# Three transformer-like layers in one fp32 kernel: mixers re-ordered, six raw and five hi/lo slots, MLP loops written out

## What was changed

The rings are resized in the same memory. The convolution's taps and the scans of the RG-LRU are spread over several units, the gelu uses tanh with one VectorE instruction fewer, the copies of turned queries, keys and inputs go to ScalarE, S5 scans four state tiles with one instruction, the attention's scores, softmax and gates move by a slot, the second norm is prepared part by part under the output projection, the SwiGLU adds into the residual stream directly, the last norm works by token tile, and the MLP's loop of two is written out.

```diff
-RAW_SLOTS, RING, AHEAD = 8, 4, 3
+RAW_SLOTS, RING, AHEAD = 6, 5, 3
...
-            with e.loop(2, **MLP_STRIDE) as g:
-                mlp_group(e, w_mlp1[layer], w_mlp2[layer], g + 1)
+            for g in (1, 2):
+                mlp_group(e, w_mlp1[layer], w_mlp2[layer], g)
...
# ScalarE: turned chunks that need no split
+                elif to[0] in ("plain", "halves"):
+                    self.eng.wait_ge(sems["turned"], T.at("turned"))
+                    if to[0] == "plain":
+                        a = nc.scalar.activation(to[1], turn_ps[:], ACT.Copy)
...
# VectorE: gelu, taps, scans
-                        ins = nc.vector.tensor_scalar(tmp[:], tmp[:], GELU_3, GELU_1, ALU.mult, ALU.add)
...
-                        nc.vector.tensor_tensor(tmp[:], tmp[:], stg[:], ALU.mult).then_inc(sems["gelu_b"], 1)
+                        nc.vector.scalar_tensor_tensor(tmp[:], tmp[:], GELU_1 / GELU_3, stg[:], ALU.add, ALU.mult
+                                                       ).then_inc(sems["gelu_b"], 1)
...
-                    return self.causal_conv(to[1])
+                    return self.conv_tap(to[1], 0)
...
-                        if j == at + 2 and prev and prev.to[0] in ("conv", "lru"):
-                            self.split_conv(prev.to[1])
+                        if prev and prev.to[0] == "conv" and j in (at + 1, at + 2):
+                            self.conv_tap(prev.to[1], j - at)
+                        if prev and (prev.to[0], j) in (("conv", at + 3), ("lru", at + 2)):
+                            self.split_conv(prev.to)
+                        if prev and prev.to[0] == "lru" and j in (1, 2):
+                            self.lru_scan(prev.to[1] // 4, j - 1)
...
-                            self.lru_scan(lru)
+                            self.lru_drive(lru)
...
+            def lru_scan(self, q, half):
+
+                self.eng.wait_ge(sems["lru_driven"], q + 1)
+                for k in (2 * half, 2 * half + 1):
...
# S5
-                    for j in range(4):
-                        t = 4 * g + j
-                        a = nc.vector.tensor_tensor_scan(dst[:, j], decay2[:, t:t + 1].to_broadcast([P, HALF]),
-                                                         src[:, j], 0.0, ALU.mult, ALU.add)
+                    src, dst, by = (ap.rearrange("p j n -> p (j n)") for ap in (src, dst, decays[:]))
+                    a = nc.vector.tensor_tensor_scan(dst, by, src, 0.0, ALU.mult, ALU.add)
...
-                k = item_step(slot, GLU - 1)
+                k = item_step(slot, GLU - 2)
                 if k is not None:
                     self.item_scores(k)
...
# the end
-                e.chunk("set" if lead else "add", (w_down2, g * KT, n * CH), x=HT, dst=acc_cols(n), n=n, units=2 * hidden, ss=False,
-                        prev=prev if n == 0 else None, more=n < NCH - 1, final=last)
+                e.chunk("into", (w_down2, g * KT, n * CH), x=HT, dst=x_cols(n), n=n, units=2 * hidden, ss=False,
+                        prev=prev if n == 0 else None, final=last, tail=last and n == NCH - 1)
...
+                    nc.scalar.activation(stg[:, m], xres[:, m, 3 * CH:4 * CH], ACT.Square, accum_out=st(SSX + 4 * m + 3)
+                                         ).then_inc(sems["squared"], 1)
+                    T.add("squared")
+                    self.tile_root(m)
```

More of the change, by code:

```diff
@@ L75 @@
     "raw5": "the same for slot 5",
-    "raw6": "the same for slot 6",
-    "raw7": "the same for slot 7",
     "stored": "a piece of the output is in DRAM",
     "rows_ready": "dt's rows stand beside the other parameters' rows",
-    "eps_ready": "eps_col is written",
+    "eps_ready": "eps_col and guard are written",
     "params_turned": "the parameters are turned in PSUM",
@@ L93 @@
     "split_hi": "scalar: the hi part of turned features is written",
-    "split_done": "vector: their lo part too, the turned PSUM is free",
+    "split_done": "vector: their lo part too (or scalar: they are copied), the turned PSUM is free",
     "squared": "scalar: sums of squares of a chunk, or of a token tile of it, are written, tmp is free",
@@ L102 @@
     "x_ready": "vector: a chunk of the residual stream (of a token tile, in a lead with a norm) is up to date",
[L103 to L106, removed]
+    "out_ready_dve": "vector: a chunk of the last two of a token tile is normed",
+    "out_ready_act": "scalar: a chunk of the first two",
+    "gelu_a": "scalar: the square, and then the tanh, of a gelu",
+    "gelu_b": "vector: the tanh's argument",
     "lam_dot": "vector: the dot products of lambda's vectors",
@@ L134 @@
     "lru_root": "scalar: sqrt(1 - a^2)",
+    "lru_driven": "vector: sqrt(1 - a^2) times the gated input of a part",
     "lru_scanned": "vector: the scan of a part",
@@ L153 @@
     "rot_stored": "a group's rotations are",
-    "b_zeroed": "gpsimd: b_w is zero",
+    "b_zeroed": "gpsimd: b_w and decays are zero",
+    "decayed": "scalar: a group's decays are in decays, zero at each state's first place",
     "b_loaded": "a group's B is back in SBUF (64 a group)",
@@ L167 @@
     "y_square": "scalar: the square of a part of y",
-    "y_scaled": "vector: the argument of its gelu's sigmoid",
-    "y_sigmoid": "scalar: the sigmoid",
-    "y_gelu": "vector: gelu of a part of y",
+    "y_scaled": "vector: the argument of its gelu's tanh",
+    "y_tanh": "scalar: the tanh",
+    "y_gelu": "vector: twice gelu of a part of y",
     "y_hi": "scalar: the hi part of two tiles of it",
     "y_lo": "vector: the lo part",
-    "gate_ready": "scalar: the glu's gate of two tiles",
-    "z_ready": "vector: times gelu(y)",
+    "gate_ready": "scalar: the tanh of the glu's gate, of two tiles",
+    "z_ready": "vector: four times the gate times gelu(y)",
     "z_hi": "scalar: the hi part of two tiles of that",
@@ L306, in build @@
         rots = [at("rot0", 144, [2, 4, HALF]), at("rot1", 148, [2, 4, HALF])]
-        t_1, t_2, g_re, g_im = (at(n, 152 + 2 * j, [4, HALF]) for j, n in enumerate(("t_1", "t_2", "g_re", "g_im")))
+        s5_v = at("s5_v", 152, [4, 4 * HALF])
+        h_re, t_1, t_2, g_re = (s5_v[:, j].rearrange("p (j n) -> p j n", j=4) for j in range(4))
+        g_im, h_im = at("g_im", 187.5, [4, HALF])[:], at("h_im", 189.5, [4, HALF])[:]
+        decays = at("decays", 200, [4, HALF])
         b_w, c_w = at("b_w", 177, [4, 4, P]), at("c_w", 185, [5, P])
-        states = [at("h_re", 187.5, [4, HALF]), at("h_im", 189.5, [4, HALF])]
+        states = [h_re, h_im]
         glu_z = [at("glu_z0", 192, [4, SEQ]), at("glu_z1", 196, [4, SEQ])]
@@ L402, in build, with turn_slot @@
             setup = chunk = gates = s5_params = glu = final = mix_at = heads_at = prepare = split_window = nothing
-            def turn_slot(self, prev, units):
-                return (4 if prev.kind in ("gelu", "rope") else min(3, units - 2)) if prev else -1
+            def turn_slot(self, prev, units, kind):
+                if prev is None:
+                    return -1
+                if prev.to[0] == "conv":
+                    return 2
+                return 4 if prev.kind == "rope" or prev.kind == "gelu" == kind else min(3, units - 2)
             def lead_psum(self, k):
@@ L412, in lead_psum, with late_psum @@
                 return [ps[:, h, 0:SEQ].rearrange("p (k s) -> p k s", s=P) for h in range(2)]
-            def late_psum(self, p):
-                return [ps.rearrange("p (k s) -> p k s", s=SEQ)
-                        for ps in ((pair[1], misc_ps)[p - 2][:, 0], (pair[1], misc_ps)[p - 2][:, 1])]
+            def late_psum(self, p, plain=False):
+                if plain and p == 2:
+                    return [turn_ps[:, 2 * h:2 * h + 2] for h in range(2)]
+                ps = (pair[1], misc_ps, None, pair[1])[p] if plain else (pair[1], misc_ps)[p - 2]
+                return [ps[:, h].rearrange("p (k s) -> p k s", s=SEQ) for h in range(2)]
             HALF = {"psum_free_act": "half_free_act", "psum_free_dve": "half_free_dve"}
@@ L569, in glu @@
                     for k in range(4):
-                        self.unit(w_glu[:, KU * k:KU * k + KU, half * CH:half * CH + CH])
+                        t = KU * Y_ORDER[k]
+                        self.unit(w_glu[:, t:t + KU, half * CH:half * CH + CH])
                         self.mix_at(GLU + 4 * half + k)
@@ L697, in chunk @@
                       more=False, final=False, gate=None, lru=None, constant=False, slot=None, slot1=None, prep=None, bank=0,
-                      stage=None, tail=False, **_):
+                      stage=None, tail=False, parts=(), xlead=None, **_):
                 T, ps = self.T, pair[bank]
                 T.add("pe", units)
-                if lead:
+                if lead and lead.kind != "plain":
                     if lead.kind == "post":
@@ L708, in chunk @@
                 else:
-                    at = self.turn_slot(prev, units)
-                    for j in range(units - AHEAD if tail else units):
```

(87 more changed lines are left out.)

272 lines of the change are left out of this document (144 added, 128 removed).

## The computation

```python
def first_block(x, ...):                     # layers 0 and 1
    for layer in range(2):
        h = rmsnorm(x, pre_mix_g[layer])
        mix = even_mixer(h, ...) if layer == 0 else rglru_mixer(h, ...)
        x = x + rmsnorm(mix, post_mix_g[layer])
        f = sq_relu_mlp(rmsnorm(x, pre_mlp_g[layer]), mlp_w1[layer], mlp_w2[layer])
        x = x + rmsnorm(f, post_mlp_g[layer])

def rglru_mixer(h, w_in, conv_w, conv_b, gate_w, gate_b, lru_lambda, w_out):
    y_branch, x_branch = split(h @ w_in)
    xc = causal_depthwise_conv(x_branch, conv_w, conv_b)          # 4 taps
    r, i = sigmoid(gates of xc)
    log_a = -8 * r * softplus(-lru_lambda)
    u = sqrt(-expm1(2 * log_a)) * (i * xc)
    hs = scan(a = exp(log_a), u)                                   # over the tokens
    return (hs * gelu(y_branch)) @ w_out

def second_block(x, ...):                    # layer 2
    hn = rmsnorm(x, norm1_g)
    q, k, v, u = split(hn @ w_in)
    x = x + concat(dilated_attention(rope(q), rope(k), v), s5_mixer(u)) @ w_out
    hn = rmsnorm(x, norm2_g)
    x = x + (silu(hn @ w_gate) * (hn @ w_up)) @ w_down
    return rmsnorm(x, final_g)

def s5_mixer(u, ...):
    bu = u @ b_bar                           # complex, per group of 16 channels
    y = gelu(real(scan(a_bar, bu) @ c) + d_skip * u)
    return y * sigmoid(y @ w_glu + b_glu)
```

## The kernel as it stood

| | us |
|---|---|
| median of 3 runs | 3256.33 |
| the profiled execution | 3255.42 |
| its span in the profile | 3253.6 |
| TensorE products busy | 3176.9 |
| VectorE busy | 1900.3 |
| ScalarE busy | 1570.9 |
| GpSimd busy | 246.5 |

### Profiler output for the unedited kernel

The page is one execution under the profiler, slowest core; times in us unless marked ns, Lnnn a source line. Parts: engine busy times, 40 slices in busy tenths (PEclk is TensorE's granted clock), DMA queues, the critical chain, the costliest instruction groups (busy, mean ns, idle before and its releaser), DMA issues.

```text
span 3253.6 us, 39421 instructions
## 1 busy us (share of the span) xinstructions
PE 3176.9 (98%) x15119; PEld 2621.1 (81%) x15119; DVE 1900.3 (58%) x2186; ACT 1570.9 (48%) x2109; POOL 246.5 (8%) x328
## 2 busy tenths in 40 slices
PE   8999999999999999999999999999989999999998
PEld 6777788888888887778888888888778888888886
DVE  4666754555555767665554555577876545445455
ACT  5655543434444668454444435553354443444444
POOL 0000000000000020010820005620000000000000
PEclk9999999999999999999999999999999999999999
DMA  7444556566666555655656667766535666665664
GB/s 228 143 149 143 182 186 195 188 188 188 192 187 203 175 170 166 191 173 186 194 184 192 188 193 227 246 208 196 163 130 162 195 193 189 190 192 192 190 192 136
DMA packets 324214, 600.70 MB, mean 185 GB/s; under 512 B 33040, under 2 KB 40128, under 8 KB 323776
## 3 DMA queue, kind: packets, MB, share of 16 engines
q1 hardware_dynamic: 321152, 592.94, 58.5%
q10 hardware_dynamic: 2880, 5.24, 0.5%
HBM read 587.09 MB, written 11.01 MB: 184 GB/s over the span
## 4 chain that ended last, share of the span: by engine, by line
PE 89%; DVE 6%; ACT 3%; issue 1%; DMA 0%; SPq 0%; ACTq 0%; DVEq 0%
PE pair L1938 28%; PE pair L1940 28%; PE pair L1939 28%; DVE lo L1182 2%; PE turn_ps L1969 1%; ACT hi L611 1%; PE pair L2284 1%; PE pair L2178 1%; PE pair L2285 0%; DVE conv_o L1285 0%; PE misc_ps L2193 0%; DVE lru_h L1555 0%; DVE xt_l L1444 0%; PE misc_ps L2207 0%; DVE t L1768 0%
## 5 line engine op out<-in xcount | busy, mean ns | idle before, releaser
L1182 DVE TENSOR_TENSOR lo<-raw,hi 128x1024 fp32r<-128x1024 f32 x1084 | 1344.7, 1243 | 1222.0 <-ACT hi L611 1209.0
L611 ACT ACTIVATE hi<-raw 128x1024 fp32r<-128x1024 f32 x1084 | 1144.5, 1060 | 1419.2 <-PE pair L1940 1393.3
L1938 PE MATMUL pair<-hi,xt_h 128*128 128x512 f32 (+1 forms) x2784 | 1100.1, 395 | 26.0 <-DVE lo L1182 11.9
L1940 PE MATMUL pair<-lo,xt_h 128*128 128x512 f32 (+1 forms) x2784 | 1084.9, 390 | 0.0
L1939 PE MATMUL pair<-hi,xt_l 128*128 128x512 f32 (+1 forms) x2784 | 1083.9, 389 | 0.0
L1938 PEld LDWEIGHTS pair<-hi,xt_h 128*128 128x128 f32 x2784 | 524.8, 189 | 148.1 <-issue 18.1
L1940 PEld LDWEIGHTS pair<-lo,xt_h 128*128 128x128 f32 x2784 | 524.7, 188 | 110.1
L1939 PEld LDWEIGHTS pair<-hi,xt_l 128*128 128x128 f32 x2784 | 525.1, 189 | 103.0
L1938 PE MATMUL pair<-hi,ht_h 128*128 128x512 f32 x1504 | 588.4, 391 | 4.9 <-DVE ht_l L1294 3.6
L1940 PE MATMUL pair<-lo,ht_h 128*128 128x512 f32 x1504 | 586.0, 390 | 0.0
L1939 PE MATMUL pair<-hi,ht_l 128*128 128x512 f32 x1504 | 585.9, 390 | 0.0
(11 more groups left out here) (300 smaller groups left out, 1576.5 us busy)
## 6 DMA issues: line engine op xcount, KB each, us to landing
raw<-in_mlp_w SPq DMA_DIRECT2D x512, 512.0 KB, 4.0
raw<-in_w_gate SPq DMA_DIRECT2D x88, 512.0 KB, 4.2
raw<-in_w_up SPq DMA_DIRECT2D x88, 512.0 KB, 4.3
raw<-in_w_down SPq DMA_DIRECT2D x88, 512.0 KB, 4.1
raw<-in_even_w_in SPq DMA_DIRECT2D x68, 512.0 KB, 3.7
raw<-in_odd_w_in SPq DMA_DIRECT2D x64, 512.0 KB, 3.9
raw<-in_w_in SPq DMA_DIRECT2D x64, 512.0 KB, 3.9
raw<-in_even_w_out SPq DMA_DIRECT2D x32, 512.0 KB, 3.7
```

The costliest lines, as they stand in the source:

```text
L611: nc.scalar.activation(hi[:, r], raw[:, slot], ACT.Copy).then_inc(sems["hi_ready"], 1)
L1182: nc.vector.tensor_tensor(lo[:, r], raw[:, slot], hi[:, r].bitcast(F32), ALU.subtract).then_inc(sems["lo_ready"], 1)
L1938: nc.tensor.matmul(to, xh[:, t0 + k, tok], h[:, k], start=s, stop=False)
L1940: mm = nc.tensor.matmul(to, xh[:, t0 + k, tok], l[:, k], start=False, stop=e)
```

## Forecast, written ahead of the run

The prediction took TensorE as the limit, busy for 3176.9 of 3253.6 us, leaving 77 us idle. RG-LRU 10, S5 and dilated attention 11.8 and the end 3.2 us sum to 25 us, giving 3231 us, range 3214 to 3245 us.

## Measured

The edit saved 1.6% of the run time.

The kernel after the change takes 3204.64 us (median of 4 runs, 3202.08 to 3207.97) against 3256.44 us before, 51.8 us less: a ratio of 0.9842 with a 95% interval of [0.9825, 0.9859]. The profiled execution took 3203.17 us, its span is 3201.4 us.

A forecast was written before the change was run, and what follows sets the result against it.

The forecast's parts named there:

- can only come from: Whole span: gain only from the remaining 77 us of idle TensorE, and only in the stages that the change rewrites.
- a higher granted clock: TensorE's clock, 0.92 in the worst stretch: shorter waits may raise it; no size given, not in the sum.
- the fifth hi/lo slot: RG-LRU stage: lets a conversion start one unit sooner; counted within that stage's 10 us, no size of its own.
- the RG-LRU's 10 us: RG-LRU stage: two thirds of 15.0 us of TensorE waits go, 9.8 us for lo parts and 5.2 us for evacuations.
- six raw slots: Raw weight slots in the rings: counted as nothing, since TensorE shows almost no idle time inside the MLP stages.
- S5's shorter program: S5 and dilated attention stage: eight scans become two, some multiplications fused; half of 7.8 us behind h_im goes, 3.9 us.
- The 4.6 us behind the copy of turned queries and keys (qk): S5 and dilated attention stage: all 4.6 us should go, since the copy moves to the idler ScalarE.
- The 3.3 us behind probs: S5 and dilated attention stage: all 3.3 us should go, since the scores come a slot earlier.
- too small: the end: Kernel's end: xres addition 1.24 us, step at L856 1.28 us and half of 1.33 us of squares leave: 3.2 us.
- The loops: MLP stages: writing the loops out counted as nothing, since TensorE shows almost no idle time there.
- The rival that the prediction named: Late weight loads: 1084 units losing 0.02 us each, mixer gains spoilt, about 3275 us; slower by over 0.2%: chance 0.03.

## Afterwards

### Why the direction was right and the size wrong

The prediction was 3231 us, with 3214 to 3245 us as its range; the time is 3204.64 us, twice the gain that was forecast (51.8 us against 25 us) and outside the range.

**The main cause.** VectorE works its program in order, and mixer work ahead of what TensorE needs next, a unit's lo part or a mixer's operand, made TensorE wait, and behind some of these waits its products ran slower too (behind one of 4.07 us, every 0.43 us in place of 0.23 us). The change shortens and moves that work, takes some of it off VectorE, and lets conversions run one unit further ahead. The rewritten programs of the mixers and of the end alone, with the old rings, took 38.5 us off; the new rings (six raw and five hi/lo slots, and one conversion moved ahead as they allow) alone 25.0 us; together 51.8 us, since both remove some of the same waits. TensorE's idle time fell by 33.6 us, from 76.7 to 43.1 us, and its busy time by 18.6 us for the same 15119 instructions.

**Step that failed: a wait was priced at its idle time, and the clock was left out of the sum.** The prediction held that the time "can only come from" TensorE's idle time, and named a higher granted clock as a possible extra "which is not in the sum". TensorE's busy time gave 18.6 us, a good third of the gain; the other 8.6 us that the sum missed are idle time, 33.6 us in place of 25 us. In the RG-LRU stages 13.8 us of idle time and 6.4 us of busy time went (318.25 to 298.04 us); in the third layer's input stage 12.9 us and 6.8 us (277.14 to 257.39 us). That busy time hangs on the waits was shown by putting waits where there had been none: in two MLP groups blocks of useless VectorE work made 57.3 us of waits, and TensorE's busy time rose from 355.44 to 377.20 us for the same products, 0.38 us for each us of waiting, with the granted clock down from 1.00 to 0.93 and 0.89. The Trainium skill, "TensorE: Matmul & The Clock Gate", section "What's actually happening", says that the array runs at 1.2 GHz when idle and at 2.4 GHz when busy; the trace agrees, with a product every 0.43 us behind a wait and every 0.23 us otherwise. The Trainium skill, "TensorE: Matmul & The Clock Gate", section "Terms", takes the penalty as the throttled time times one less the granted share. By that the mean granted clock of the two groups would give an estimate of 0.07 x 209.0 + 0.11 x 225.5 = 39 us; the run measured 21.8 us, and the measurement decides: part of the time at the lower level lay inside the waits, where no product ran (in the wait that ended at 803.76 us the granted clock was 0.50 from 799.00 us on).

One part of the 18.6 us is not a steady gain. In the first layer's output stage, busy time is 98.75 us in the profile of the changed kernel, 102.12 us before, and 101.99 and 101.98 us in profiles of the changed kernel with the RG-LRU's taps and scans, or S5's VectorE program, put back, which alters nothing in that stage. All four profiles have the same wait of 3.21 us just ahead of the stage; behind it the granted clock stayed at 1.00 in the changed kernel's profile (to 269 us) and was 0.83 to 0.84 in the three others (to 268 us), so the same wait does not cost the same each time. The idle time of the stage went from 4.16 to 2.17 us.

**Step that failed: the rings.** The prediction let the fifth hi/lo slot help inside the RG-LRU's 10 us only, and counted six raw slots as nothing. The second is right for weight loads: ScalarE's conversions waited for one twice, 4.2 us in all, before and after alike. The first is wrong: the new rings alone gave 25.0 us, of which 12.1 us in the RG-LRU stages (318.25 to 306.20 us) and 11.6 us in the third layer's input stage (277.14 to 265.50 us).

**Step that failed: what S5's shorter program is worth.** In the third layer's input stage TensorE waited 7.8 us for h_im, the end of a group's VectorE work in S5. Half of that was to go because eight scans became two and products were fused. The wait fell further, to 2.5 us, but not for that reason: with S5's VectorE program put back as it had been it is 2.9 us, and the stage took 257.81 us instead of 257.39 us. The new rings alone bring it to 3.7 us; with the old rings and the new program 5.4 us stay. The 4.6 us behind the copy of turned queries and keys (qk) were to go altogether; 1.8 us stayed, now behind ScalarE's copy, as TensorE still waits for one there. With the new rings alone the 4.6 us stay. The 3.3 us behind probs, the softmax of the dilated attention, were to go because the scores come a slot earlier. They went, but the new rings alone, with the scores at their old place, left only 0.3 us of them.

**Step that was right in kind: the RG-LRU.** Two thirds of 15.0 us of waits were counted, 10 us; 13.8 us of idle time went. It is luck that this 15.0 us is close to the 15.1 us of idle time in the three stages: the waits counted came from a wider window, with 3.6 us outside the stages, and left out one of 3.6 us inside, behind a lo part of turned features. Spreading the scans is worth 3.7 us beside the rings (2.1 us idle, 1.6 us busy), measured by putting them back in a block; spreading the taps, which the prediction named too, nothing. That the waits behind ScalarE's evacuations followed from such blocks is not shown: with the blocks back none returned. The rest is the slots and the shorter programs, which were not taken apart further.

**Step that was too small: the end.** Three pieces were to leave the chain behind the last product, 3.2 us: a separate addition, a step of 1.28 us on ScalarE, and half of the squares. From the last product to the last store's issue the chain is 3197.00 - 3194.04 = 2.96 us in place of 3247.23 - 3240.89 = 6.34 us, 3.4 us less. Not counted was the time from there to the end of the span: 3201.38 - 3197.00 = 4.4 us in place of 6.4 us, with smaller last stores. Together 5.4 us.

**The loops** were counted as nothing. Written out alone they gave 0.9994 [0.9985, 1.0004] of the time before, and the stretches of the middle MLP groups are 1.1 us shorter.

**What the change lost.** The last group of the second MLP became 2.5 us longer, with 1.4 us of TensorE's waits behind GpSimd's b_pad, which prepares S5's parameters there. With the old rings it is 187.83 us, as before, with the new rings alone 192.64 us; so the rings bring it. GpSimd's own instructions take longer there: it is busy for 118.6 us before and 118.1 us with the old rings, 134.9 us after and 134.2 us with the new rings alone. Why was not isolated. The rival that the prediction named, late weight loads with six raw slots, did not come true: with the new rings alone the kernel is faster, not slower. (1084 units at 0.02 us are 21.7 us, so that rival's time was 3278 us rather than 3275 us.)

### What to carry to other kernels

Where TensorE is busy all along but for short waits, sum up the waits and then ask what the products behind each one cost: here a us of waiting cost 0.38 us more in slower products where waits were put in, and 0.46 and 0.53 us went with each us in the RG-LRU stages and the third layer's input stage. When the waits come from an engine that works its program in order, one more slot of slack and shorter blocks of work do part of the same job, so measure each alone before adding them up. A fusion on an engine that looks loaded can be worth almost nothing: here it took 3.4 us off VectorE's busy time in a stage and 0.4 us off the stage.

### What the runs showed that was not expected

GpSimd's products hold up VectorE in the RG-LRU. The kernel after, GpSimd's timeline (start, us, engine, line, operation), and then VectorE's:

```profile
1227.46 2.52 POOL L2473 TENSOR_TENSOR lru_h<-ht_h,ht_l 128x1024 f32<-128x1024 f32 x1 [22.15 <-ACT gate_i L950]
1230.06 2.66 POOL L2584 TENSOR_TENSOR lru_x<-gate_i,lru_h 128x1024 f32<-128x1024 f32 x1
```

```profile
1223.46 1.27 DVE L1614 TENSOR_TENSOR_SCAN lru_h<-lru_a,lru_s 128x256 f32<-128x256 f32 x2
1225.96 1.23 DVE L1234 TENSOR_TENSOR lo<-raw,hi 128x1024 fp32r<-128x1024 f32 x1 [1.23 <-ACT hi L624]
1227.10 3.43 DVE L1614 TENSOR_TENSOR_SCAN lru_h<-lru_a,lru_s 128x256 f32<-128x256 f32 x2
1230.46 4.49 DVE L1234 TENSOR_TENSOR lo<-raw,hi 128x1024 fp32r<-128x1024 f32 x2
```

Beside GpSimd's product of 2.52 us two scans take 3.43 us, where the two scans before them, with GpSimd idle, took 1.27 us; beside the product of 2.66 us two lo parts take 4.49 us, the longer of them 3.36 us instead of 1.23 us. The Trainium skill, "SBUF — State Buffer", section "SBUF: two separate sides", says that VectorE's instructions with two SBUF inputs and GpSimd's that read SBUF take a shared port pair in turn, for a whole instruction each; these rows agree.
